# The output product's last four half tiles in twos by halves of k, and the top-k rounds dealt anew

**Trace summary.** The page is one execution under the profiler, slowest core; times in us unless marked ns, Lnnn a source line. Parts: engine busy times, 40 slices in busy tenths (PEclk is TensorE's granted clock), DMA queues, the critical chain, the costliest instruction groups (busy, mean ns, idle before and its releaser), DMA issues.

```text
span 745.5 us, 9614 instructions
## 1 busy us (share of the span) xinstructions
PE 674.3 (90%) x3403; PEld 428.9 (58%) x3403; DVE 407.0 (55%) x866; ACT 293.6 (39%) x542; POOL 92.9 (12%) x150
## 2 busy tenths in 40 slices
PE   1899999989999899999999999989899979788885
PEld 0348766667677677778777888843333323233322
DVE  2354049998888876686767735635342112111127
ACT  5144346543867487421335343531212212111114
POOL 3042314020001110000000000130221211111100
PEclk9999999999999999999999999999999989999998
DMA  8960204032030300775776292999999999999992
GB/s 332 404 188 1 91 23 122 1 113 95 19 113 2 106 8 1 307 276 193 264 313 226 85 366 92 419 377 416 420 419 419 420 418 420 419 421 413 415 363 114
DMA packets 50319, 179.27 MB, mean 240 GB/s; under 512 B 9641, under 2 KB 13844, under 8 KB 36446
## 3 DMA queue, kind: packets, MB, share of 16 engines
q1 hardware_dynamic: 44502, 166.78, 57.1%
q0 software_dynamic: 4752, 8.18, 3.1%
q10 hardware_dynamic: 1016, 3.68, 1.3%
HBM read 174.13 MB, written 12.59 MB: 250 GB/s over the span
## 4 chain that ended last, share of the span: by engine, by line
PE 45%; DVE 25%; DMA 9%; issue 8%; ACT 7%; SPq 6%; DVEq 0%; POOL 0%; ACTq 0%; POOLq 0%; PEldq 0%
PE psA L501 6%; PE psS L916 6%; PE psA L503 6%; PE psA L502 6%; PE psA L945 4%; SPq L1131 4%; DVE mk_mem L1913 4%; PE psG L916 4%; DVE m L1912 4%; PE psA L496 3%; DMA arena<-in_w_e_up_dram 2%; DVE gla_mem L1881 2%; DVE arena_r L1867 2%; DMA y_dram<-sig_mem,tables 2%; ACT arena_r L1377 2%
## 5 line engine op out<-in xcount | busy, mean ns | idle before, releaser
L501 PE MATMUL psA<-arena_r 128*128 128x512 f32 x320 | 128.6, 402 | 0.0
L503 PE MATMUL psA<-arena_r 128*128 128x512 f32 x320 | 124.9, 390 | 0.0
L502 PE MATMUL psA<-arena_r 128*128 128x512 f32 x320 | 124.8, 390 | 0.0
L916 PE MATMUL psS<-arena,kv 128*64 128x512 f32 x224 | 63.0, 647 | 10.6 <-issue 8.6
L501 PEld LDWEIGHTS psA<-arena_r 128*128 128x128 f32 x320 | 60.1, 188 | 20.6 <-issue 8.9
L503 PEld LDWEIGHTS psA<-arena_r 128*128 128x128 f32 x320 | 60.1, 188 | 13.2
L502 PEld LDWEIGHTS psA<-arena_r 128*128 128x128 f32 x320 | 60.2, 188 | 11.5
L1867 DVE TENSOR_TENSOR arena_r<-arena,arena_r 128x1024 fp32r<-128x1024 f32 (+1 forms) x37 | 61.4, 1685 | 8.4 <-ACT arena_r L1377 7.5
L916 PE MATMUL psG<-arena,kv 128*64 128x512 f32 x208 | 58.4, 612 | 4.5 <-issue 4.2
L1377 ACT CAST arena_r<-arena 128x1024 fp32r<-128x1024 f32 (+1 forms) x34 | 49.9, 1498 | 17.3 <-DMA arena<-in_w_in_dram 9.1
L2389 DVE TENSOR_TENSOR sig_mem<-sig_mem,psS 128x256 f32<-128x256 f32 x8 | 4.9, 615 | 81.3 <-ACT sig_mem L1713 81.3
(11 more groups left out here) (455 smaller groups left out, 1305.4 us busy)
## 6 DMA issues: line engine op xcount, KB each, us to landing
arena<-in_w_e_gate_dram SPq DMA_DIRECT2D x24, 1024.0 KB, 17.2
arena<-in_w_e_up_dram SPq DMA_DIRECT2D x24, 1024.0 KB, 19.6
arena<-in_w_in_dram SPq DMA_DIRECT2D x10, 2048.0 KB, 8.0
arena<-in_w_e_down_dram SPq DMA_DIRECT2D x12, 1024.0 KB, 19.8
gvs<-in_w_ada_dram SPq DMA_DIRECT2D x11, 1024.0 KB, 6.9
qs_mem<-in_w_e_down_dram SPq DMA_DIRECT2D x10, 1024.0 KB, 23.1
arena<-in_w_ada_dram SPq DMA_DIRECT2D x4, 2048.0 KB, 16.4
mk_mem<-in_w_ada_dram SPq DMA_DIRECT2D x5, 1024.0 KB, 10.6
```

The costliest lines, as they stand in the source:

```text
L501: nc.tensor.matmul(acc, lhs[0], rhs[0], start=start, stop=False)
L502: nc.tensor.matmul(acc, lhs[0], rhs[1], start=False, stop=False)
L503: return nc.tensor.matmul(acc, lhs[1], rhs[0], start=False, stop=stop)
L916: last = nc.tensor.matmul(ps[g][64 * q:64 * q + 64, :].rearrange("p (g f) -> p g f", g=2), h2g[:, b, k, 64 * q:64 * q + 64], gu, start=(k ...
```

**Starting point.**

| what | before |
|---|---|
| median of the runs | 749.06 us |
| the profiled execution's own time | 747.37 us |
| its span in the profile | 745.5 us |
| PE, DVE, ACT busy | 674.3, 407.0, 293.6 us |
| DMA moved | 179.27 MB |

**Reference program.**

```python
idx_score = jnp.einsum('bqhs,bqh->bqs', jax.nn.relu(logits), wib)     # per query block
_, sel = lax.top_k(jnp.where(visible, idx_score, -jnp.inf), 128)      # the keys kept
...
mix = gates[:, :, 0] * y_gla + gates[:, :, 1] * y_dsa
out = mix @ w_out[l]                                                  # 512 x 1024 by 1024 x 1024
x = x + gate_m * rmsnorm(out, g_post_mix[l])
h = rmsnorm(x, g_pre_ffn[l]) * (1.0 + scale_f) + shift_f
y = hier_moe(h, w_router_g[l], ..., w_e_gate[l], w_e_up[l], w_e_down[l])
x = x + gate_f * rmsnorm(y, g_post_ffn[l])
```

**Patch.** The four half tiles of tiles 2 and 3 are done by `out_two(n)`: both tiles' half n together, first k 0 to 3 of tile 2 and of tile 3, then k 4 to 7 of each. Both accumulators are taken at its start. It signals after the first half of k, each time, and SyncE issues the gate weights of the second set after the first such signal (the up weights when the first half is done), and the third set's gate weights after the second. Turns, logits and first rows of the last tiles stand in another order on TensorE; ScalarE stores the rows of tile 1 one place earlier; VectorE routes tile 1 before it scales tile 2. The 48 rounds are dealt as 28 in the index steps and 20 in the units, before 20 and 28.

```diff
@@ -62,8 +62,8 @@
 NONE = 2048.0
 NU = TT * PAIRS
 MOE_G = ("G", "S0")
-INDEX_ROUNDS = (0, 0, 0, 0, 4, 3, 4, 3, 4, 2, 0, 0)
-UNIT_ROUNDS = (5, 2, 3, 2, 3, 2, 2, 1, 2, 2, 2, 2, 0, 0, 0, 0)
+INDEX_ROUNDS = (0, 0, 0, 0, 4, 4, 4, 4, 4, 3, 3, 2)
+UNIT_ROUNDS = (4, 1, 2, 2, 2, 1, 2, 1, 2, 0, 3, 0, 0, 0, 0, 0)
 OV_LOADS = len(range(1, NPAIR, 3))
 WITH_PRODUCT = (0, 2, 4, 5, 6, 8, 9, 10)
 INSIDE = (1, 3, 7, 11)
@@ -794,9 +794,25 @@
                     if logits is not None and k == 3:
                         router(logits)
                     last = out_step(a, tt, w, k)
-                    if (tt, n, k) == (TT - 1, 1, 3):
-                        last.then_inc(out_half_read, 1)
                 last.then_inc(full, 1)
+
+            def out_two(n, turn=None, logits=None):
+
+                split_wait(("out", n))
+                w = parts(("out", n), KD)
+                a = [take_next("A", ("out", tt, n)) for tt in (2, 3)]
+                for part in range(2):
+                    for i in range(2):
+                        for k in range(4 * part, 4 * part + 4):
+                            if turn is not None and (i, k) == (1, 2):
+                                x1_turn(turn)
+                            if logits is not None and (i, k) == (0, 7):
+                                router(logits)
+                            last = out_step(a[i][0], 2 + i, w, k)
+                        if part:
+                            last.then_inc(a[i][1], 1)
+                        elif i:
+                            last.then_inc(out_half_read, 1)
 
             def ranks(tt):
 
@@ -860,20 +876,20 @@
             out_half(1, 0, turn=0)
             out_half(1, 1, logits=0)
             ranks(0)
-            out_half(2, 0, turn=1)
-            out_half(3, 0, logits=1)
+            out_two(0, turn=1, logits=1)
             ranks(1)
-            out_half(2, 1)
-            out_half(3, 1, turn=2)
-            router(2)
+            out_two(1)
             slots(0)
             slots(1)
+            x1_turn(2)
             first_rows(0, (0,))
+            router(2)
+            first_rows(0, (1,))
             x1_turn(3, ("S0", "A0"))
+            first_rows(1, (0,))
             router(3)
             ranks(2)
-            first_rows(0, (1,))
-            first_rows(1)
+            first_rows(1, (1,))
             first_rows(2, (0,))
             ranks(3)
             first_rows(2, (1,))
@@ -1096,15 +1112,18 @@
             down(0, 0, 0)
             down(0, 1, 1)
 
+            sp.wait_ge(out_half_read, 1)
+            for q in range(2):
+                sp.dma_start(gu_sets[1][q][:, 0:2048], weg_v[2 + q]).then_inc(we_in[1], 16)
             product_done(sp, ("out", 0))
-            gate_up(1, 0, 2)
-            gate_up(1, 1, 3)
+            for q in range(2):
+                sp.dma_start(gu_sets[1][q][:, 2048:4096], weu_v[2 + q]).then_inc(we_in[1], 16)
             def third_gate_up(n):
                 for q in range(2):
                     src = (weg_v, weu_v)[n]
                     sp.dma_start(gu_sets[2][q][:, 2048 * n:2048 * (n + 1)], src[4 + q]).then_inc(we_in[2], 16)
 
-            sp.wait_ge(out_half_read, 1)
+            sp.wait_ge(out_half_read, 2)
             third_gate_up(0)
             down(1, 0, 2)
             filled(sp, ("out", TT - 1, 1))
@@ -1668,8 +1687,8 @@
             out_squares(1, 1)
             out_root(1)
             x1_part(1)
+            store_rows(1)
             out_squares(2, 0)
-            store_rows(1)
             out_squares(3, 0)
             out_squares(2, 1)
             out_root(2)
@@ -2271,8 +2290,8 @@
             position(0)
             turned(1)
             root_x1(1)
+            route(1)
             out_scaled(2, 0)
-            route(1)
             out_scaled(3, 0)
             position(1)
             for tt in range(2):
```

**Forecast.** It took TensorE and VectorE to bound 100 to 260 us, TensorE 420 to 475 us, and DMA from about 487 us. Sum: 749.1 + 3 (rounds) + 4 (output product) - 1 (early loads) = 755 us, range 746.5 to 761.5.

**Effect.** Slower: a run takes 1.5% more time than it did.

The changed kernel takes 758.73 us (median), before 748.91 us beside it; the ratio of the runs is 1.0149, 95% interval 1.0126 to 1.0171. It is slower by 1.5%, clear of the noise and within 2%. The two medians are 9.8 us apart, 1.3%. One of the four executions of the kernel before took 1138.71 us: it moves that median by 0.1 us and stands outside the ratio. The profiled execution took 759.58 us with a span of 757.8 us, 12.3 us over the span before.

What follows compares the result with a forecast made beforehand.

Steps and rivals of the forecast that it cites:

- 3 us for the rounds: Index phase and attention units: net cost of dealing 28 instead of 20 rounds early, put at +2 to +4 us.
- 4 us for the output product: Output product: rows of tile 3, and with them the third set's loads, come some 4 to 5 us later.
- More rounds ahead of the attention units: Index phase: 8 more rounds make the first unit's probabilities 9.9 us later; TensorE's idle time in the units bounds what returns.
- Two accumulators taken at once: Output product: taking both accumulators before the first matmul adds stalls of 1.9 us and, before the second pair, 1.7 us.
- Tile 2 ends later within the pair: Output product: tile 2 ends 2.7 us later within the pair, part of tile 3's rows coming 4 to 5 us later.
- Early gate loads worth nothing, or 1 us: Ahead of the loads' restart: 2 MB issued 5 us earlier fill a hole whose end moves later, giving nothing or 1 us.
- The end moves with the restart of the loads: From about 487 us DMA queues run at 420 GB/s to the experts' end, so a delayed restart delays the end.

**Why the prediction was right, and where its sizes were off.**

The prediction was 755.0 us with a range of 746.5 to 761.5, under 1% slower; the measured time is 758.73 us, inside the range, and 1.5% slower. Its reasons held, two of its terms were too small: 3 us for the rounds, where 5.7 us were measured, and 4 us for the output product, where 6.6 us were.

The main cause is that both parts of the change make TensorE wait for VectorE, and that these waits delay the point from which the DMA queues run full, up to the last expert's weights. The new deal of the rounds put alone into the kernel before cost 5.7 us (752.7 against 747.0 us), the changed kernel with the old deal 6.6 us (753.6 us). The second half of the third weight set, which waits for the normed rows of the last tile (tile 3), was issued at 500.96 us instead of 486.58, and the last weights landed 14.0 us later.

**More rounds ahead of the attention units.** The prediction said that VectorE, full in the index phase, gives the first attention unit's probabilities 9.9 us later with 8 more top-k rounds ahead of them, that TensorE waits for them in order, and that a net 2 to 4 us stays. Measured: the turn of these probabilities came 8.8 us later, so the first half held. The net was mis-sized: 6.8 us stood at the start of the output product, and 5.5 us with the new deal alone. The prediction let TensorE's idle time in the units pay most of it back. It paid back less: the shift was 9.2 us at the scores of unit 2, 6.7 at unit 8 and 5.4 at unit 12. (At unit 10 it was 3.7, but there only the kernel before had its fall of the clock behind it, 0.91 from 220 to 240 us; the changed kernel's, 0.83, came from 240 to 260 us.) Then 1.4 us came on again. Of these, 1.1 us lie in the 43 us behind the scores of the last unit, where the granted clock from 280 to 300 us was 0.94, before 1.00; all six traced kernels with another deal of the rounds have such a fall there (0.86 to 0.94), and the changed kernel with the old deal has none. The rest, 0.3 us, stays open. Most of the first delay is set by how far VectorE is behind at the end of the second unit: with five of the 33 rounds up to that point moved from ahead of the first softmax to behind it, the kernel took 754.7 us. The place counts too: with 27 rounds up to that point, as before, but five of them moved ahead of the first softmax, it took 750.6 us. Beside both, the kernel before took 747.8 us.

**Two accumulators taken at once.** The two-tile form takes both accumulators before its first matmul. Predicted were stalls of 1.9 and 1.7 us from that; the trace shows 1.98 and 1.73 us, ended both times by VectorE's release of the accumulator. What the prediction lacked was what follows the first stall: matmuls of 0.63 us instead of 0.39, so that nine of them took 3.7 us instead of 2.1, another 1.7 us; the granted clock from 455 to 460 us was 0.79. With the second accumulator taken only before tile 3's first matmul, the first stall and the slow matmuls were gone, the second stall was 0.76 us, the way from the start of the output product to the third set's last loads was 4.7 us shorter, and the time fell to 755.3 us.

**Tile 2 ends later within the pair.** The prediction named this (2.7 us) and put the rows of tile 3 at 4 to 5 us later in all; they came 7.6 us later, counted from the start of the output product. Of these, 4.8 us lie in the product itself (57.2 us instead of 52.4 to the last half tile), where the stalls and slow matmuls are. The rest is that tile 2's squares, residual and turns now stand right ahead of tile 3's on ScalarE and VectorE, and the prediction gave this no time of its own. The last half tile was full at 486.3 us and its squares started at 489.15; before it was 474.71 and 474.72 us. This part, 2.8 us from product to loads (14.7 us instead of 11.9), is read from the traces; no run took it away alone, and the new orders of work on ScalarE, VectorE and TensorE were not tried by themselves.

**Early gate loads worth nothing, or 1 us.** So the prediction had it for the gate weights of the second set, which the change issues earlier. That held. With these 2 MB issued 6.9 us later, when the first half of the product is done, the kernel took 759.28 us against 758.73, and the third set's last loads went out at 500.57 us against 500.96. The early loads fill the DMA queues sooner, but the next loads wait for tile 3's rows, so the queues ran at 149 GB/s in the 10 us ahead of the restart (490 to 500 us), where before the change they had 349 GB/s (480 to 490 us). Early bytes helped nothing here, as the next ones came no earlier.

**The end moves with the restart of the loads.** That held: 14.4 us at the restart, 14.0 us at the last landing. The span grew by only 12.3 us, as the last 16 gate and up matmuls took 3.67 us instead of 5.37. In the one trace of the kernel before, the granted clock was 0.78 and 0.88 from 710 to 720 us, and 1.00 after the change. The prediction has no term for it, and it may be chance.

**What to carry to other kernels.**

Here TensorE lost time at its first waits for VectorE, and a lighter load later gave only part of it back: deal side work so that the busy partner is not behind at the first results that the other one needs. Take an accumulator just before its first matmul, not with its group; that was worth 3.4 us here. Bytes loaded early are worth something only if the transfer behind them isn't held by something that the same change makes later.

**What the runs showed of the hardware.**

A stall of 1.98 us in a long run of matmuls was followed by matmuls of 0.63 us, where 0.39 us is usual, in the changed kernel, with its order alone, and with its gate loads issued late; behind stalls of 1.73 and 0.76 us the matmuls stayed at 0.39 us. In the index phase TensorE's 5.25 busy us of 10 were followed by 10 us at a granted clock of 0.72, and the same happened with the deal alone (5.08 us, then 0.69). Such means lie between the two levels, 1.2 and 2.4 GHz. The Trainium skill, on the page "TensorE: Matmul & The Clock Gate", section "What's actually happening", describes a gate that passes half or all of the clock pulses by how busy the engine has been; the falls behind these waits agree. The first stall of the changed kernel thus cost nearly twice its length, 1.98 us and 1.7 us more.
